# A 1024-wide input projection as three rounded products per block of 256 tokens, with its weights in a ring of four loads and four rounded halves

## The diff under test

The 50 groups become 25 pieces of 256 columns. For each piece ScalarE writes a rounded high half into slots 4 and 5 of the ring, which hold four such halves, and VectorE writes the remainder over the raw weights in slots 0 to 3. Each of a group's 8 chunks is then three matmuls on rounded operands, in place of one in float32. The tokens are divided in the same way on their way out of PSUM. The loads of the front of the kernel use only slots 0 to 3, `lru_w` among them, and the first output projection's weights wait for the last group. Two buffers of the recurrence move from `x_tok`, now the home of the tokens' low part, into the unused end of the gates; the gates stored there (groups 43 to 49) wait for the end of the recurrence, and `x` is loaded again after the last group.

```diff
@@ -50,6 +51,8 @@
 
 LAG = 3
 RING, UNIT = 6, KD * 512
+FRONT, HELD = 4, 4
+N_IN_PIECE = N_IN // 2
 BANKS = 8
 UV, VV = 8, 12
 IDX_SETS, GATE_SETS = 8, 4
@@ -127,11 +130,12 @@
         self.count[by] += 1
         self.freed[name] = (by, self.count[by])
 
-    def add_unit(self, name, loads, last, slot=None):
+    def add_unit(self, name, loads, last, slot=None, before=None):
         slot = self.at % RING if slot is None else slot
         self.loaded[slot] += 16 * len(loads)
-        before = [u for u in self.units if u[1] == slot]
-        self.units.append((name, slot, loads, last, before[-1][3] if before else None))
+        if before is None:
+            before = ([None] + [u[3] for u in self.units if u[1] == slot])[-1]
+        self.units.append((name, slot, loads, last, before))
         self.unit[name] = (slot, self.loaded[slot])
         self.at += 1
 
@@ -164,7 +168,7 @@
         pr(("km", c), "scalar")
     for t in range(TILES):
         pr(("vm", t), "scalar")
-    transposed("hT")
+    transposed("hT", "vector")
     for c in range(C_V):
         pr(("in", c), "scalar")
         if c >= 1:
@@ -266,19 +270,23 @@
     def rows_of(w, k0, nk):
         return w.rearrange("(k p) n -> p k n", p=P)[:, k0:k0 + nk, :]
 
+    front_slot = itertools.cycle(range(FRONT))
     for u in range(2):
         pl.add_unit(("mem_kv", u), [(0, KD, 512, cols_of(a["w_mem_kv"][0], 512 * u, 512))],
-                    [("km", MH - 1), ("vm", TILES - 1)][u])
+                    [("km", MH - 1), ("vm", TILES - 1)][u], next(front_slot))
     for u in range(13):
         n = min(512, N_IN * P - 512 * u)
         last = ("in", min(4 * u + 3, N_IN - 1)) if u != 2 else ("in", 11)
-        pl.add_unit(("w_in", u), [(0, KD, n, cols_of(a["w_in"][0], 512 * u, n))], last)
+        pl.add_unit(("w_in", u), [(0, KD, n, cols_of(a["w_in"][0], 512 * u, n))], last, next(front_slot))
         if u == (LRU_BEFORE[0] - 1) // 4:
             pl.add_unit("lru_w", [(0, 12, P, a["lru_wr"][0].rearrange("d h c e -> c (d h) e")),
-                                  (12 * P, 12, P, a["lru_wi"][0].rearrange("d h c e -> c (d h) e"))], ("lru", 1, LB - 1))
+                                  (12 * P, 12, P, a["lru_wi"][0].rearrange("d h c e -> c (d h) e"))], ("lru", 1, LB - 1),
+                        next(front_slot))
+    pl.at += (FRONT - pl.at) % RING
     for br, (name, nk) in enumerate((("p_attn", AH), ("p_lru", LB), ("p_mem", MH))):
         for u in range(2):
-            pl.add_unit((name, u), [(0, nk, 512, cols_of(a[name][0], 512 * u, 512))], ("merge", br, 4 * u + 3))
+            pl.add_unit((name, u), [(0, nk, 512, cols_of(a[name][0], 512 * u, 512))], ("merge", br, 4 * u + 3),
+                        before=("in", N_IN - 1) if br == 0 else None)
     for u in range(HALVES):
         pl.add_unit(("w_out", u), [(0, KD, 512, cols_of(a["w_out"][0], 512 * u, 512))], ("out1", TILES - 1, u))
 
@@ -406,13 +414,13 @@
 
     s_buf, p_buf, pt_buf = attention_scratch()
     lru_ri = region[:, 0:12 * S].rearrange("p (b g s) -> p b g s", b=LB, g=2)
-    lru_a = x_flat[:, 0:LB * S].rearrange("p (b s) -> p b s", b=LB)
-    lru_sq = x_flat[:, LB * S:LB * S + S]
     xc = work_flat[:, 0:LB * S].rearrange("p (b s) -> p b s", b=LB)
     qa, ka, va = area(AH * S, S), area(AKV * S, S), area(TILES * AKV * HD, AKV * HD)
     xl, gl = area(LB * S, S), area(LB * S, S)
     qm, km, vm = area(MH * S, S), area(MH * S, S), area(TILES * MH * HD, MH * HD)
     gates = area(24 * S, S)
+    LRU_GATES = 24 - LB - 1
+    lru_sq, lru_a = gates[:, LRU_GATES, :], gates[:, LRU_GATES + 1:24, :]
 
     rope_cos, rope_sin = region[:, 0:S], region[:, S:2 * S]
     ang, turns, rope_t = region[:, 2 * S:3 * S], region[:, 3 * S:4 * S], region[:, 4 * S:6 * S].rearrange("p (b s) -> p b s", b=2)
@@ -489,7 +497,21 @@
         ff_hi, ff_low, silu_r = rounded("ff_hi", FC * S), rounded("ff_low", FC * S), rounded("silu_r", 2 * S)
         ring_hi = [rounded(f"ring_hi{i}", UNIT // 2) for i in range(2)]
     assert act_r.free_size() == KD * S and work_r.free_size() == KD * S
-    act_hi, act_low = (t.rearrange("p (k s) -> p k s", k=KD) for t in (act_r, work_r))
+    act_hi, act_low, h_low = (t.rearrange("p (k s) -> p k s", k=KD) for t in (act_r, work_r, x_r))
+
+    def in_piece(i, words):
+        n = 512 if i < N_IN_PIECE - 1 else 256
+        return words[:, 0:KD * n].rearrange("p (k n) -> p k n", n=n)[:, :, i * 256 % n:i * 256 % n + 256]
+
+    in_unit = lambda i: pl.unit["w_in", i // 2]
+    in_raw = lambda i: in_piece(i, slot(in_unit(i)[0]))
+    in_low = lambda i: in_piece(i, ring_low[in_unit(i)[0]])
+
+    def in_hi(i):
+        at = i % HELD * UNIT // 2
+        return ring_low[FRONT + at // UNIT][:, at % UNIT:at % UNIT + UNIT // 2].rearrange("p (k n) -> p k n", n=256)
+
+    in_end = lambda i: ("v", TILES - 1) if i == C_V // 2 else ("in", 2 * i + 1)
     ff_hi, ff_low = (t.rearrange("p (f s) -> p f s", f=FC) for t in (ff_hi, ff_low))
 
     def dense_piece(i, words):
@@ -549,6 +571,7 @@
     v_used = sem("v_used")
     zeros_ready, forget_exp, forget_e, cum_ready = (sem(n) for n in ("zeros_ready", "forget_exp", "forget_e", "cum_ready"))
     silu_ready, ff_ready, down_used = sem("silu_ready"), sem("ff_ready"), sem("down_used")
+    h_hi_ready, in_hi_ready, in_low_ready = sem("h_hi_ready"), sem("in_hi_ready"), sem("in_low_ready")
     act_hi_ready, dense_hi_ready, dense_low_ready = sem("act_hi_ready"), sem("dense_hi_ready"), sem("dense_low_ready")
     ff_hi_ready, ff_low_ready = sem("ff_hi_ready"), sem("ff_low_ready")
     router_exp, router_e, routed, picked = (sem(n) for n in ("router_exp", "router_e", "routed", "picked"))
@@ -744,7 +767,7 @@
         for i in range(2, 4):
             load_row(i)
 
-        pool.wait_ge(lru_done, 2)
+        pool.wait_ge(product_ready, pl.nth["in", N_IN - 1])
         pool.dma_start(x_tok[:, :, :], a["x"][0].rearrange("(t p) n -> p t n", p=P)).then_inc(x_again, 16)
         pool.wait_ge(merged, KD)
         pool.dma_start(mem2T[:, :, :], a["mem_2_T"].rearrange("(k p) s -> p k s", p=P)).then_inc(mem2_in, 16)
@@ -846,22 +869,40 @@
         transposed("memT")
         root()
         act.wait_ge(cols_in, 16)
+        def round_in(i):
+            act.wait_ge(weight_in[in_unit(i)[0]], in_unit(i)[1])
+            if i >= HELD:
+                act.wait_ge(product_ready, pl.nth[in_end(i - HELD)])
+            act.activation(in_hi(i), in_raw(i), ACT.Copy).then_inc(in_hi_ready, 1)
+
+        def projected(c, dst, func=ACT.Copy, **kw):
+            copy_out(("in", c), dst, func, **kw)
+            if c % 2 and c // 2 + HELD < N_IN_PIECE:
+                round_in(c // 2 + HELD)
+
         for c in range(MH):
             copy_out(("km", c), km[:, c, :])
+        for i in range(2):
+            round_in(i)
         for t in range(TILES):
             copy_out(("vm", t), vm[:, t, :])
-        transposed("hT")
+        for k in range(KD):
+            bank = wait_product(act, ("hT", k))
+            act.activation(act_hi[:, k, :], bank[:, 0:S], ACT.Copy).then_inc(h_hi_ready, 1)
+        for i in range(2, HELD):
+            round_in(i)
         rope_tables(0)
         act.wait_ge(lam_exp, 1)
         act.activation(sp_e, sp_z, ACT.Exp).then_inc(lam_exp, 1)
         for c in range(C_V):
-            copy_out(("in", c), qa[:, c, :] if c < C_K else ka[:, c - C_K, :])
+            projected(c, qa[:, c, :] if c < C_K else ka[:, c - C_K, :])
         for t in range(TILES):
             copy_out(("v", t), va[:, t, :])
+        round_in(C_V // 2 + HELD)
         for c in range(C_XL, C_GL):
-            copy_out(("in", c), xl[:, c - C_XL, :])
+            projected(c, xl[:, c - C_XL, :])
         for c in range(C_GL, C_QM):
-            copy_out(("in", c), gl[:, c - C_GL, :], ACT.Gelu_apprx_tanh)
+            projected(c, gl[:, c - C_GL, :], ACT.Gelu_apprx_tanh)
         def decays(d):
             act.wait_ge(lru_done, d)
             for b in range(LB):
@@ -883,11 +924,13 @@
 
         def branch_gates(c0, c1):
             for c in range(c0, c1):
-                copy_out(("in", c), gates[:, c - C_G, :], ACT.Sigmoid, bias=col("gate_b", c - C_G))
+                if c == C_G + LRU_GATES:
+                    act.wait_ge(lru_done, 2)
+                projected(c, gates[:, c - C_G, :], ACT.Sigmoid, bias=col("gate_b", c - C_G))
 
         decays(0)
         for c in range(C_QM, C_G):
-            copy_out(("in", c), qm[:, c - C_QM, :])
+            projected(c, qm[:, c - C_QM, :])
         lru_roots(0)
         branch_gates(C_G, LRU_BEFORE[1])
         decays(1)
@@ -1192,12 +1235,33 @@
         transposes("hT", work, 2)
         wait_freed(pe, ("hT", KD - 1))
         qk = lambda c: qa[:, c, :] if c < C_K else ka[:, c - C_K, :]
+        def projected(c):
+            bank = begin(("in", c))[:, 0:S]
+            pe.wait_ge(in_low_ready, c // 2 + 1)
+            hi, low = (w[:, :, c % 2 * P:(c % 2 + 1) * P] for w in (in_hi(c // 2), in_low(c // 2)))
+            for k in range(KD):
```

(44 more changed lines are left out.)

## The program it belongs to

```python
h = rmsnorm(x, g_mix[l])                      # 256 x 1024
proj = h @ w_in[l]                            # 1024 x 6400
q_a, k_a, v_a, x_l, gate_l, q_m, gates = jnp.split(proj, offs, axis=-1)   # 768 256 256 768 768 512 3072
...
attn_out = windowed_gqa(rope(q_a), rope(k_a), v_a, attn_sink[l])
xc = centred_depthwise_conv(x_l, conv_w[l], conv_b[l])
lru_out = bidir_rglru(xc, lru_wr[l], ...) * jax.nn.gelu(gate_l)       # two directions, a scan each
kv_m = rmsnorm(mem, g_mem[l]) @ w_mem_kv[l]
mem_out = memory_cross_attention(q_m, k_m, v_m)
g = jax.nn.sigmoid(gates + gate_b[l])
merged = g[0] * (attn_out @ p_attn[l]) + g[1] * (lru_out @ p_lru[l]) + g[2] * (mem_out @ p_mem[l])
x = x + merged @ w_out[l]
...                                           # expert lookup, then the second block
```

## Where the time went without the edit

| | before |
|---|---|
| time, median of 3 | 2485.06 us (2484.81 to 2487.67) |
| time of the profiled execution | 2491.96 us |
| its span | 2490.1 us |
| TensorE matmuls, busy | 2231.0 us (90%), 9150 instructions |
| VectorE busy | 1481.9 us (60%) |
| ScalarE busy | 1012.6 us (41%) |
| HBM read | 676.21 MB |

### One profiled run, no edit

How to read it: one execution, slowest core, us unless ns; L and a number is a source line. 1 busy time by engine, 2 the same in 40 slices (tenths; PEclk the granted TensorE clock), 3 DMA queues, 4 the chain that set the end, 5 groups by cost and what they waited for, 6 DMA issues and landing times. The chain is left out here.

```text
span 2490.1 us, 26902 instructions
## 1 busy us (share of the span) xinstructions
PE 2231.0 (90%) x9150; PEld 1585.7 (64%) x9151; DVE 1481.9 (60%) x2470; ACT 1012.6 (41%) x1538; POOL 502.5 (20%) x530
## 2 busy tenths in 40 slices
PE   7999999777777777899899999879999999999995
PEld 5888868322222222367599786568778787787884
DVE  3333327766666665514454412469888898898885
ACT  2153202321212121205343313457667676676673
POOL 0000005777777777600000000000000000000000
PEclk9999999999999999999999999989999999999998
DMA  9433328999999999973253530099999999999991
GB/s 359 141 130 127 119 87 311 363 410 409 409 409 409 409 409 409 408 266 102 93 187 128 203 118 0 8 347 324 349 337 333 349 337 341 343 335 353 328 342 61
DMA packets 354621, 678.52 MB, mean 272 GB/s; under 512 B 13472, under 2 KB 221472, under 8 KB 354400
## 3 DMA queue, kind: packets, MB, share of 16 engines
q1 hardware_dynamic: 278720, 401.24, 47.7%
q0 software_dynamic: 75808, 276.07, 28.0%
HBM read 676.21 MB, written 1.05 MB: 272 GB/s over the span
## 5 line engine op out<-in xcount | busy, mean ns | idle before, releaser
L1265 PE MATMUL psum<-weight_ring,region 128*128 128x512 f32 x1024 | 498.7, 613 | 149.9 <-DMA weight_ring<-in_peer_v,region 135.4
L1924 DVE TENSOR_TENSOR weights_low<-weight_ring,piece_hi 128x2048 fp32r<-128x2048 f32 (+1 forms) x288 | 594.7, 2110 | 51.3 <-ACT piece_hi L1046 46.1
L1046 ACT ACTIVATE piece_hi<-weight_ring 128x2048 fp32r<-128x2048 f32 (+1 forms) x288 | 499.2, 1768 | 45.0 <-PE psum L1445 34.3
L1265 PEld LDWEIGHTS psum<-weight_ring,region 128*128 128x128 f32 x1024 | 176.5, 190 | 471.5 <-issue 433.1
L1774 DVE CUSTOM_DVE_ANT_0 weight_ring<-weight_ring,psum 128x1024 f32<-128x1024 f32 x224 | 273.5, 1221 | 215.3 <-DMA weight_ring<-in_peer_u,region 215.3
L1139 PE MATMUL psum<-actT,weight_ring 128*128 128x256 f32 x1488 | 330.7, 383 | 6.1 <-ACT actT L799 6.1
L1139 PEld LDWEIGHTS psum<-actT,weight_ring 128*128 128x128 f32 x1488 | 285.7, 192 | 47.0 <-ACT actT L799 5.2
L1432 PE MATMUL psum<-piece_hi,tokens_hi 128*128 128x512 f32 x704 | 285.1, 405 | 7.6 <-DVEq L1973 4.8
L758 POOL DMA_INDIRECT weight_ring<-in_peer_u,region x256 | 249.3, 974 | 155.6 <-DVE region L1753 63.6
L1433 PE MATMUL psum<-weights_low,tokens_hi 128*128 128x512 f32 x704 | 278.1, 395 | 0.0
L1434 PE MATMUL psum<-piece_hi,tokens_low 128*128 128x512 f32 x704 | 278.1, 395 | 0.0
(11 more groups left out here) (275 smaller groups left out, 2800.6 us busy)
## 6 DMA issues: line engine op xcount, KB each, us to landing
weight_ring<-in_w_exp_in SPq DMA_DIRECT2D x176, 1024.0 KB, 11.7
weight_ring<-in_w_exp_out SPq DMA_DIRECT2D x48, 1536.0 KB, 6.9
weight_ring<-in_w_in SPq DMA_DIRECT2D x12, 2048.0 KB, 13.3
weight_ring<-in_w_ffn_in SPq DMA_DIRECT2D x22, 1024.0 KB, 7.0
weight_ring<-in_w_exp_out SPq DMA_DIRECT2D x8, 2048.0 KB, 9.6
weight_ring<-in_w_out SPq DMA_DIRECT2D x6, 2048.0 KB, 7.9
weight_ring<-in_w_in_fox SPq DMA_DIRECT2D x5, 2048.0 KB, 7.8
weight_ring<-in_w_ffn_out SPq DMA_DIRECT2D x6, 1536.0 KB, 6.3
```

Source lines behind the costliest of these rows:

```text
L1046: act.activation(dst, src, ACT.Copy).then_inc(e_hi, 1)
L1265: ins = pe.matmul(psum[:, peer_bank(t, half), :], diag[:, k, :], v_row(n)[:, 512 * half:512 * half + 512], start=(s < TILES and k == 0), s ...
L1924: dve.tensor_tensor(low_of(n), piece(n), hi_of(n).bitcast(F32), ALU.subtract).then_inc(e_low, 1)
```

## On the chip

Run time stayed within half a per cent, down by 0.45%.

| | before | changed |
|---|---|---|
| time, median of 5 | 2487.67 us (2484.81 to 2490.57) | 2475.19 us (2474.38 to 2477.84) |
| ratio | 1 | 0.9955, 95% interval 0.9943 to 0.9966 |
| span of the profiled execution | 2490.1 us | 2476.0 us |
| TensorE matmuls, busy | 2231.0 us | 2204.8 us, 9550 instructions |
| attention of the first block starts at | 234.5 us | 220.2 us |

Three of the five times of the kernel before are those of the first table. Ratios are of fast runs alone; the one slow run on record is one of ten executions of the kernel with everything but the rounded products, which took 9517.53 us.

A forecast was written before the change was run, and what follows sets the result against it. TensorE was taken to bound the kernel from about 48 to 235 us, in the projection. The terms 28 - 2 - 10 - 5 = 11 us saved gave 2474 us, with 2463 to 2484 as the range.

The forecast's parts named there:

- 50 groups, TensorE: Projection: a group takes 2.86 us as 24 rounded matmuls in place of 3.42 us in float32, removing 28 us.
- start of the projection: Projection's start: two roundings (3.5 us) stand ahead of the rope tables and first copies, 2 us of waiting.
- wait ahead of group 32: Late unit with groups 36 to 39: exposed load (7.8 us), a rounding and a copy before group 32, 10 us.
- wait ahead of group 44: Backward recurrence on VectorE: two roundings and remainders in its middle, group 44's remainder behind it, 5 us.
- the two outer waits: The forecast's waits at the start of the projection, 2 us, and ahead of group 44, 5 us.
- the middle wait: The forecast's wait ahead of group 32, behind the late load of groups 36 to 39, 10 us.

## Review

### Why the prediction was right

The prediction said 2474 us, 11 us less than before, and the kernel took 2475.19 us: 12.5 us less by the medians, 11 us by the ratio 0.9955 (0.9943 to 0.9966) and 14.1 us by the spans of the two profiled executions. The main cause is the shorter group on TensorE. In float32, twelve groups in a row took 41.44 us, 3.453 us each; as 24 rounded matmuls a group took 2.85 us (four groups from 206.16 to 217.55 us). Over 50 groups that is 30.2 us, of which about 13 us are given back at one late load of weights. A kernel with all of the change's loads, ring and buffers, but float32 products, had a ratio of 0.9996 (0.9987 to 1.0006) to the kernel before, so nothing else of the change brings anything that can be measured. The account of the 14.3 us by which the attention starts earlier:

| | predicted, us | measured, us |
|---|---|---|
| 50 groups, TensorE | -28 | -30.2 |
| start of the projection | +2 | +0.9 of waiting, +1.5 at half clock |
| wait ahead of group 32 | +10 | +10.1 |
| half clock behind it | not foreseen | +2.6 |
| wait ahead of group 44 | +5 | +0.5 |
| sum | -11 | -14.6 |

- **The groups: right, 2 us small.** For the float32 group the prediction divided 40 us by the 187 matmuls listed in a 40 us stretch. Instructions that overlap its edges are counted whole; a run of known length, 192 matmuls in 41.44 us, gives 0.216 us and not 0.214. For the rounded group it took the 0.119 us of a matmul in the rounded feed-forward layer, and the projection's matmuls showed the same. The Trainium skill, page "FP8 and Floating Point Precision", section "TensorE Precision Notes", says that true float32 takes four passes through the array. The trace agrees: a chunk of 256 columns in float32 took 0.432 us, four times the 0.107 us of 256 columns at 2.4 GHz, and three rounded matmuls took 0.356 us.
- **The wait ahead of group 32: right in place, cause and size.** The unit with groups 36 to 39 shared its slot with the recurrence's matrices, so its load was issued at 155.48 us, when their last product had ended, and had landed at 163.25 us, 7.8 us later. ScalarE, which had stood for it for 17.4 us, then rounded (1.9 us) before it copied group 30, whose bank group 32 needed: TensorE idled 10.1 us. With the unit in another slot (and the one behind it in the slot of the matrices), the wait was gone and the projection 12.9 us shorter; the kernel took 2460.84 us, ratio 0.9889, which holds another 2.3 us by a clock that stayed up behind the projection.
- **The half clock behind a wait: missed.** After the 10.1 us of idling the granted clock was 0.50, that is 1.2 GHz, and 27 matmuls started 0.213 us apart in place of 0.119: 2.6 us. After the 2.55 us of idling at the start of the projection another 16 did: 1.5 us. The prediction counted each wait at its own length only. The Trainium skill, page "TensorE: Matmul & The Clock Gate", section "Wait — 56ns, not 53.3ns?", gives N / 1.2 GHz from start to start at the lower level, for 256 columns an estimate of 213 ns, and N / 2.4 GHz plus 2.5 ns at the upper, an estimate of 109 ns. The trace agrees with the first to the nanosecond; at the upper level it shows 119 ns, and the measurement decides.
- **The start of the projection: right sum, wrong cause.** The prediction put 2 us on two roundings ahead of the rope tables. TensorE never waited for them. It waited for the tokens' low part, which VectorE writes after ScalarE's high part: from the start of the transposes to the first product 4.60 us in place of 3.70, and the half clock behind.
- **The wait ahead of group 44: mis-sized, 5 us for 0.5.** The prediction saw two remainders in the middle of VectorE's backward recurrence and the remainder for group 44 behind it, and let TensorE, there 34 us after group 32, wait 5 us for it: 39 us in all. The remainder was ready after 37.3 us (165.57 to 202.9). The two remainders took the place of a wait of 4.66 us for ScalarE's roots that the recurrence had before, so that from first operation to last it took 26.0 us, and 25.5 before (the prediction read 25.4). TensorE in turn needed 36.9 us to come to group 44 and not 34, as it ran part of the way at half clock. This wait and the one ahead of group 32 are one chain: when ScalarE was made to read two banks before it asked for the late load, the wait ahead of the recurrence's banks fell to 6.5 us, the one ahead of group 44 rose to 4.1 us, and the time stayed within the noise (ratio 0.9957 against 0.9955).

So the sum was 3.6 us short of the gain in the account: 2.2 us from the groups and 5.6 us from the two outer waits, less 4.1 us for the clock and 0.1 us for the middle wait. That the time came so close is partly luck: the 5.6 us by which the two outer waits were set too high paid for the 4.1 us at half clock that were not foreseen. Some 0.7 us are not placed: the account comes to 14.6 us and the transposes ahead of the projection also began 0.35 us earlier, against 14.3 us seen.

### What to carry to other kernels

When an in-order engine has to prepare a load ahead of time, it asks for it earlier than the consumer did, so look for the one load whose slot comes free late: as long as TensorE read the raw weights itself that load was free, and with a rounding ahead it took 13 of the 30 us that the shorter groups brought. Follow what the waiting engine does next, too: moving the wait off one bank only moved it to the next link of the chain, and a different slot removed it. And allow for matmuls at 1.2 GHz behind a TensorE wait of some microseconds, here 2.6 us on top of 10.1 and 1.5 us on top of 2.55.

### What the runs showed of the hardware

- The clock does not answer to the length of the wait alone. After 2.55 us of idling at the start of the projection it was granted at half (16 matmuls 0.213 us apart), and after 1.65 us in the kernel before it was not. Behind the projection, it fell after a wait of 2.06 us and again after one of 1.89 us in the kernel before (0.51 from 240 to 243 us, 0.59 from 359 to 362 us), in the changed one and in the one where ScalarE reads two banks before it asks for the late load. It stayed at 1.00 after both waits in two others (all of the change but the rounded products, and the late unit in another slot). The two falls together are worth about 2 us: from the attention's start to the lookup it took 206.1, 206.2 and 205.9 us with them, 203.9 and 204.0 without. The first costs 0.3 to 0.6 us, with short products and further waits behind it, the second 1.7 us, with float32 products in a row behind it. What decides whether the clock falls was not tried.
- A rounded matmul of 256 columns, each with new 128x128 weights, starts every 119 ns at the full clock and every 213 ns at half, so halving the clock costs a factor of 1.8 and not 2. What limits the upper rate was not tried.
